# A gated delta scan on one core: two groups of matmuls and the products of a later chunk take other places in each step

**Profiler page.** The page is one execution under the profiler, slowest core; times in us unless marked ns, Lnnn a source line. Parts: engine busy times, 40 slices in busy tenths (PEclk is TensorE's granted clock), DMA queues, the critical chain, the costliest instruction groups (busy, mean ns, idle before and its releaser), DMA issues.

```text
span 3816.4 us, 56694 instructions
## 1 busy us (share of the span) xinstructions
PE 3333.0 (87%) x24667; PEld 2751.8 (72%) x24667; DVE 2303.4 (60%) x3149; ACT 988.7 (26%) x1464; POOL 416.9 (11%) x218
## 2 busy tenths in 40 slices
PE   7988797578887699999999887995888979999997
PEld 5777685367776377888888676783667768888885
DVE  5768475367775444444444565995555656666666
ACT  4543142121110222111111343112445311121122
POOL 2510053000000400000000122220000101111110
PEclk9998798589998699999999998997999989999998
DMA  4400254112111211111111212104000111111111
GB/s 135 131 28 10 67 165 129 35 31 36 29 36 44 94 66 28 50 50 50 50 50 50 77 39 72 45 28 96 1 1 3 54 57 49 45 56 45 46 54 61
DMA packets 261824, 209.29 MB, mean 55 GB/s; under 512 B 87001, under 2 KB 223976, under 8 KB 260936
## 3 DMA queue, kind: packets, MB, share of 16 engines
q1 hardware_dynamic: 247751, 180.50, 16.1%
q10 hardware_dynamic: 13824, 25.17, 2.1%
HBM read 172.84 MB, written 30.95 MB: 53 GB/s over the span
## 4 chain that ended last, share of the span: by engine, by line
PE 70%; DVE 17%; ACT 6%; DMA 2%; POOL 2%; SPq 2%; issue 2%; DVEq 0%; ACTq 0%; POOLq 0%
PE ps L1922 22%; PE ps L1937 15%; PE ps L1785 5%; PE ps L614 4%; PE ps L615 4%; PE ps L616 4%; PE ps L2599 2%; PE ps L1359 2%; PE ps L2577 2%; DVE s_Z L1528 2%; DVE s_tmp L1527 2%; DVE Yc L2506 2%; PE ps L669 1%; PE ps L2587 1%; SPq L1333 1%
## 5 line engine op out<-in xcount | busy, mean ns | idle before, releaser
L2895 DVE TENSOR_TENSOR H<-H,ps 128x1024 f32<-128x1024 f32 x256 | 312.6, 1221 | 182.5 <-PE ps L1937 175.7
L2087 DVE TENSOR_TENSOR fsum<-fsum,ps 128x1024 f32<-128x1024 f32 x168 | 205.1, 1221 | 311.6 <-PE ps L1937 309.4
L1937 PE MATMUL ps<-dh,hh 128*128 128x512 f32 x864 | 340.3, 394 | 17.9 <-DVE hl L1902 13.2
L1937 PE MATMUL ps<-dl,hh 128*128 128x512 f32 x864 | 338.9, 392 | 0.0
L1937 PE MATMUL ps<-dh,hl 128*128 128x512 f32 x864 | 338.9, 392 | 0.0
L1922 PE MATMUL ps<-hn_h,uh 128*128 128x512 f32 x704 | 275.6, 392 | 7.0 <-DVE ul L1626 4.6
L1922 PE MATMUL ps<-hn_l,uh 128*128 128x512 f32 x704 | 274.9, 391 | 0.0
L1922 PE MATMUL ps<-hn_h,ul 128*128 128x512 f32 x704 | 274.8, 390 | 0.0
L1922 PE MATMUL ps<-hx_h,uh 128*128 128x512 f32 x512 | 201.2, 393 | 7.8 <-DVE hx_l L1902 5.3
L1937 PEld LDWEIGHTS ps<-dh,hh 128*128 128x128 f32 x864 | 163.9, 190 | 55.9 <-DVE hl L1902 14.4
L1922 PE MATMUL ps<-hx_l,uh 128*128 128x512 f32 x512 | 201.1, 393 | 0.0
(11 more groups left out here) (473 smaller groups left out, 7734.2 us busy)
## 6 DMA issues: line engine op xcount, KB each, us to landing
aw<-in_w_ada_dram ACTq DMA_DIRECT2D x96, 256.0 KB, 2.9
uw<-in_w_mlp_dram SPq DMA_DIRECT2D x32, 512.0 KB, 4.2
dw<-in_w_mlp_dram SPq DMA_DIRECT2D x32, 512.0 KB, 5.2
uw<-in_ffn_gate_dram SPq DMA_DIRECT2D x22, 512.0 KB, 4.0
uw<-in_ffn_up_dram SPq DMA_DIRECT2D x22, 512.0 KB, 5.3
dw<-in_ffn_down_dram SPq DMA_DIRECT2D x22, 512.0 KB, 6.0
cw<-in_w_in_dram SPq DMA_DIRECT2D x20, 512.0 KB, 3.9
o_w<-in_w_out_dram SPq DMA_DIRECT2D x16, 512.0 KB, 13.5
```

The lines of the kernel that those rows point to most:

```text
L1937: mm = pe.e.matmul(ps[:, 2 * pair + hf, :], v[s][:, blk(t)], w[:, half(hf)], start=(m == 0), stop=(m == 2))
L2087: return dve.c.tensor_tensor(f, f, new, ALU.add) if g else dve.c.tensor_copy(f, new)
L2895: return dve.c.tensor_tensor(h, h, self.ps[:, 4 + 2 * (t % 2):6 + 2 * (t % 2), :], ALU.add)
```

**Old kernel.**

- three runs, median (lowest to highest): 3820.86 us (3817.68 to 3827.39)
- the profiled execution's own time: 3817.68 us
- its span: 3816.4 us
- PE busy: 3333.0 us (87%)
- VectorE busy: 2303.4 us (60%)
- ScalarE busy: 988.7 us (26%)
- GpSimd busy: 416.9 us (11%)

**Computes.**

```python
def rwkv7_scan(r, decay, k, v, kk, b, reverse):
    ...
    def step(S, inp):
        r_t, w_t, k_t, v_t, kk_t, b_t = inp
        sa = jnp.einsum('bhij,bhj->bhi', S, -kk_t)
        S = (S * w_t[:, :, None, :] + sa[..., None] * b_t[:, :, None, :]
             + v_t[..., None] * k_t[:, :, None, :])
        return S, jnp.einsum('bhij,bhj->bhi', S, r_t)

    S0 = jnp.zeros((B, H, N, N), r.dtype)
    _, y = lax.scan(step, S0, xs, reverse=reverse)
    return jnp.moveaxis(y, 0, 1)

y = (rwkv7_scan(r_h, heads(decay[:, :, 0]), k_h, v_h, kk, b_h, False)
     + rwkv7_scan(r_h, heads(decay[:, :, 1]), k_h, v_h, kk, b_h, True))
```

**Modification.** No operation is added or taken away. On PE, `tr` now stands ahead of `ss`, `ss` ahead of `p4`, and `yy` between `p4` and `l4`. The running sums move from even to odd u, with the exponentials; the same seven blocks are summed. On VectorE, `nm` and `mm` stand ahead of `S`, `scaled` follows `S` directly, `y` moves behind `t4`, and the products move from ahead of `scaled` to behind `xt`, just ahead of the substitution. The waits go along. SyncE's program is the same.

```diff
@@ rwkv_scan_pe
-                    if u % 2 and (u + 3) // 2 < NBLK:
-                        pe.wait_ge(act["Ei", (u + 3) // 2, d])
+                    if u % 2 == 0 and u // 2 + 1 < NBLK:
+                        pe.wait_ge(act["Ei", u // 2 + 1, d])
...
-            if u >= 0:
-                for d in range(2):
-                    pe.wait_ge(act["U", u, d])
...
-                    self.heads_pe(d, 3, CH, 0, ((lambda l, H: BKT[H, l, 1, :], v), (lambda l, H: BKT[H, l, 0, :], lambda l, H: self.U[H, l, :])), "ss", u, d)
-            if u >= 0:
-                for d in range(2):
-                    pe.wait_ge(dve["S", u, d])
-                    self.heads_pe(d, 3, CH, 0, ((lambda l, H: S[H, l, :], lambda l, H: AR[H, l, 1, :]), (v, lambda l, H: MM[H, l, 1, :]),
-                                                (lambda l, H: self.U[H, l, :], lambda l, H: NM[H, l, 1, :])), "yy", u, d)
             if n < NSUB:
...
                     tr.then_inc(*pe.one("tr", n, d))
+            if u >= 0:
+                for d in range(2):
+                    pe.wait_ge(act["U", u, d])
+                    if u:
+                        pe.wait_ge(dve["y", u - 1, d])
...
             if 0 <= m < NSUB:
...
                     self.heads_pe(d, 0, CH, 0, ((lambda l, H: NM_m[H, l, 0, :], lambda l, H: ZZ[H, l % 4, l // 4, 0, :]),), "p4", m, d)
+            if u >= 0:
+                for d in range(2):
+                    pe.wait_ge(dve["S", u, d])
...
             if 0 <= m < NSUB:
                 for d in range(2):
                     pe.wait_ge(dve["t4", m, d])
...
                     mm.then_inc(*pe.one("l4", m, d))
-            if u % 2 == 0 and (u + 4) // 2 < NBLK:
+            if u % 2 and (u + 3) // 2 < NBLK:
...
-                self.cum_pe((u + 4) // 2)
+                self.cum_pe((u + 3) // 2)
@@ rwkv_scan_act
-            if u % 2 == 0 and (u + 4) // 2 < NBLK:
-                exps((u + 4) // 2)
+            if u % 2 and (u + 3) // 2 < NBLK:
+                exps((u + 3) // 2)
@@ rwkv_scan_dve
+                if m < NSUB:
+                    for d in range(2):
+                        dve.wait_ge(dve["S", u, d])
+                        dve.e.tensor_tensor(Sn[:, L[d]], Sn[:, L[d]], rep_last(self.F[m % 3][:, L[d]], CH), ALU.mult).then_inc(*dve.one("scaled", m, d))
...
-            if u + 3 < NSUB:
-                products(u + 3)
-            if u >= 0 and m < NSUB:
-                for d in range(2):
-                    dve.e.tensor_tensor(Sn[:, L[d]], Sn[:, L[d]], rep_last(self.F[m % 3][:, L[d]], CH), ALU.mult).then_inc(*dve.one("scaled", m, d))
...
+            if u + 3 < NSUB:
+                products(u + 3)
             if n < NSUB:
                 self.substitute_dve(n)
```

More of the change, by code:

```diff
@@ L1409, in rwkv_scan_pe @@
                     self.heads_pe(d, 2, CH, 256, ((lambda l, H: XT[H, l, :], lambda l, H: self.Rn[H, l, :]),), "uu", u, d)
-            if u >= 0:
-                for d in range(2):
-                    pe.wait_ge(act["U", u, d])
-                    if u:
-                        pe.wait_ge(dve["y", u - 1, d])
-                    self.heads_pe(d, 3, CH, 0, ((lambda l, H: BKT[H, l, 1, :], v), (lambda l, H: BKT[H, l, 0, :], lambda l, H: self.U[H, l, :])), "ss", u, d)
-            if u >= 0:
-                for d in range(2):
-                    pe.wait_ge(dve["S", u, d])
-                    self.heads_pe(d, 3, CH, 0, ((lambda l, H: S[H, l, :], lambda l, H: AR[H, l, 1, :]), (v, lambda l, H: MM[H, l, 1, :]),
-                                                (lambda l, H: self.U[H, l, :], lambda l, H: NM[H, l, 1, :])), "yy", u, d)
             if n < NSUB:
@@ L1429, in rwkv_scan_pe @@
                     tr.then_inc(*pe.one("tr", n, d))
+            if u >= 0:
[3 more added lines that the diff above has]
+                        pe.wait_ge(dve["y", u - 1, d])
+                    self.heads_pe(d, 3, CH, 0, ((lambda l, H: BKT[H, l, 1, :], v), (lambda l, H: BKT[H, l, 0, :], lambda l, H: self.U[H, l, :])), "ss", u, d)
             if 0 <= m < NSUB:
@@ L1438, in rwkv_scan_pe @@
                     self.heads_pe(d, 0, CH, 0, ((lambda l, H: NM_m[H, l, 0, :], lambda l, H: ZZ[H, l % 4, l // 4, 0, :]),), "p4", m, d)
+            if u >= 0:
+                for d in range(2):
+                    pe.wait_ge(dve["S", u, d])
+                    self.heads_pe(d, 3, CH, 0, ((lambda l, H: S[H, l, :], lambda l, H: AR[H, l, 1, :]), (v, lambda l, H: MM[H, l, 1, :]),
+                                                (lambda l, H: self.U[H, l, :], lambda l, H: NM[H, l, 1, :])), "yy", u, d)
             if 0 <= m < NSUB:
@@ L1561, in rwkv_scan_dve @@
             n, m = u + 2, u + 1
-            if u >= 0:
-                S, Sn = self.S[u % 2], self.S[(u + 1) % 2]
-                for d in range(2):
-                    dve.wait_ge(pe["ss", u, d])
-                    dve.e.tensor_tensor(Sn[:, L[d]], S[:, L[d]], self.hb(d, 3), ALU.add).then_inc(*dve.one("S", u, d))
             if n < NSUB:
@@ L1573, in rwkv_scan_dve @@
             if u >= 0:
+                S, Sn = self.S[u % 2], self.S[(u + 1) % 2]
+                for d in range(2):
+                    dve.wait_ge(pe["ss", u, d])
+                    dve.e.tensor_tensor(Sn[:, L[d]], S[:, L[d]], self.hb(d, 3), ALU.add).then_inc(*dve.one("S", u, d))
+                if m < NSUB:
+                    for d in range(2):
+                        dve.wait_ge(dve["S", u, d])
+                        dve.e.tensor_tensor(Sn[:, L[d]], Sn[:, L[d]], rep_last(self.F[m % 3][:, L[d]], CH), ALU.mult).then_inc(*dve.one("scaled", m, d))
+            if 0 <= m < NSUB:
+                for d in range(2):
+                    dve.wait_ge(pe["p4", m, d])
+                    dve.e.tensor_tensor(self.T[:, L[d]], self.hb(d, 0), rep(self.lev_mask[:, 0, d], 4), ALU.mult).then_inc(*dve.one("t4", m, d))
+            if u >= 0:
                 for d in range(2):
```

**Estimate beforehand.** Bound in turn by SyncE's DMA chain through DRAM and the VectorE-TensorE ping-pong. +62 us in 15 steps, +3 in u = 14, and +13 less 3 for the clock made +75, put at 3895 us, range 3866 to 3935.

**Effect.** The edit cost 1.6% of the run time.

Slower. The changed kernel took 3884.0 us (median of 4 runs, 3876.6 to 3892.4), the one before 3820.8 us in the same comparison: a ratio of 1.0164, 95% interval 1.0148 to 1.0179. Forecast were 3895 us and +75; measured are +63.

A forecast was written before the change was run, and what follows sets the result against it.

The forecast's parts named there:

- the clock: TensorE falling to half clock behind the wait for `ZZ` every second step, 1.7 us each: +13 us, less 3 for earlier `ZZ`.
- `yy` on the path: Between `p4` and `l4` on TensorE: `yy` delays `l4` by its full 2.97 us per step, 4.7 with a clock fall.
- Products behind `xt`: On VectorE ahead of the substitution: products lose the cover of the `ZZ` load and cost their full 3.47 us.
- `tr` and `ss` at no cost: On TensorE ahead of `p4`: done by about +6, 2 us before `ZZ` is there, so cost 0.
- The running sums: In odd u, between `l4` and `p5`: same number, 3.65 us each; products' new wait for the exponentials costs 0.
- The 29.6 us: Step u = -1, without `yy`: `p4` at 7.19, then 1.21 + 8.46 + 3.47 + 9.26 us, together 29.6.
- The sum: The 15 steps between first and last substitution's copy: 471.7 us against 410.2, +62; +65 with u = 14, at full clock.
- No new wait on `N16` or the exponentials: At the substitution and products: `N16` lands at about +16.7, before the substitution at +21.20; exponentials end before `xt`, cost 0.
- Rival C: Larger loss: two clock falls behind `ZZ` in every step, +51 us on the +65, 3934 us; chance 15%.

The follow-up runs named there:

- the new order: Kernel before with `scaled` and products behind the masks, ahead of `t4`, `y` behind `t4`, TensorE `ss`, `tr`, `yy`, `p4`; 3810.9 us against 3821.3, ratio 0.9971.

**Why the prediction was right, and which step was mis-sized.**

The direction, the mechanism and the size hold; one term, the clock, does not. In the profile of the changed kernel the steps without sums (u = 0 to 12) take 30.18 us on average, forecast 30.46; those with sums 33.33, forecast 33.65; u = 13 takes 26.81, forecast 27.0.

- *`yy` on the path.* Right in kind, 2.57 us a step and not 2.97. The 2.97 ran from `yy`'s first matmul to `tr` and held a short wait for the second half of `S`; and of the 1.21 us between `p4` and `l4` about 0.2 had been a wait for `t4`, which `yy` now fills. I had said that nothing fits there for free.
- *Products behind `xt`.* From the end of `xt` to the substitution it is 3.6 us, 3.8 in steps with sums, forecast 3.47.
- *`tr` and `ss` at no cost.* True in the changed kernel, where `yy` comes after `ZZ` anyhow. But it is no free move: the second half of `S` started at +6.0 to +7.5 (u = 0 to 13), where I had `S` and `scaled` done by about +6, and with `yy` back in its place it costs 11 us of the scan.
- *The running sums.* Their exponentials cost nothing, as forecast. But in the changed kernel one sum more lies on the path, that of u = -1. The 29.6 us that I gave this step held it, and I did not name it as a cost of the move.
- *The clock.* This is the step that failed. I put +13 us on the path, for a fall behind the wait for `ZZ` in every second step. From `l4` to the end of `xt` it takes 5.34 us without sums and 8.60 with them in 13 of the 14 steps u = 0 to 13 (forecast 5.27 and 8.46), and `p4` to `l4` takes 3.78 in all: no fall is there. The falls that came (the steps have 0.83 to 0.91, where three steps of the kernel before had 1.00) lie in the masks, `tr` and `ss`, ahead of `p4`. I had taken the wait for `ZZ` as some 3 us; with `tr` and `ss` at half clock ahead of it, 0 to 2.4 us are left of it (1.3 on average), and no fall followed. That the shorter wait is the reason is likely, but no run tests it. Only u = -1 has half clock on the path, 1.8 us of the 2.3 by which it is longer than forecast (31.9 for 29.6): `p4` and `l4` lie in a fall that had begun ahead of the step. So of the +13 us 1.8 are there. One step more, u = 8, takes 1.2 us longer from `l4` to `xt`, at a granted clock of 1.00: TensorE pauses for 1 us in the middle of `l4`, for nothing that the profile shows.
- *The sum.* At full clock the 15 steps were forecast at +61.5 us. Less 5.6 for `yy`, plus 3 for the products, 1.4 for `l4` to `xt` (0.07 a step, 0.14 with sums), 1.8 for the clock and 1.2 for the pause, less 4 because `ZZ` lands at +7.99 on average and not at +8.28, that is 59.3; measured are 59.7. That +61.5 came so close is in part luck, since misses of 9.6 us down and of 7.4 up nearly cancel. Of the 12 us between the forecast +75 and the measured +63, the clock is 11.
- *No new wait on `N16` or the exponentials.* Right: the copy L1514 follows the products in all steps.

These are `p4` and the start of `l4` in u = -1, at half clock (`p4` takes 1.97 us and not 1.15), and the pause in the `l4` of u = 8:

```profile
806.07 1.97 PE L1359 MATMUL ps<-s_ZZ,s_NM 64*64 64x64 f32 x32 [2.85 <-DMA s_ZZ<-zd_dram]
807.83 0.48 PE L1446 MATMUL ps<-s_T,s_ZZ 64*64 64x64 f32 x4
...
1096.81 0.28 PE L1446 MATMUL ps<-s_T,s_ZZ 64*64 64x64 f32 x3 [1.02 <-issue]
```

Held against the kernel before in place of the forecast, the same 59.7 us look otherwise. The forecast took one step of the kernel before, with 1.21 us from `p4` to `l4` and full clock; its average is 2.10 us there, since in most steps `t4` stood behind `y` and the products, and 7 of the 14 steps had a fall between `l4` and `xt`.

| u = 0 to 13, changed less before | us |
|---|---|
| start of `p4` | -3.3 |
| `p4` to `l4` | +23.5 |
| `l4` to the end of `xt` | -7.8 |
| end of `xt` to the substitution | +40.3 |
| the step u = -1 (products 3.8, running sum and clock 3.7, a wait for `N16` gone) | +7.0 |

The loss is not the sum of what each part gives back alone: 48.3 (products) + 26.5 (`ss` and `yy`) is 75 us of a scan that lost 60. A move is hidden or not by whatever stands last beside it.

The Trainium skill ("TensorE: Matmul & The Clock Gate", "HAM oscillation — how this bites in real kernels") tells of a kernel in which TensorE waits for a DMA after each burst of matmuls, and each next burst starts at half clock. The trace agrees for the longer of the two waits: TensorE ran `tr` at half clock, after 6.29 us of waiting, in all steps u = 0 to 13. The wait ahead of `p4`, 2.4 us at most in these steps, was followed by no fall. Rival C, which put two falls behind `ZZ` in each step, is out.

**What to carry to other kernels.**

Ask of an in-order engine what it will do while a DMA is under way, and keep there work whose inputs are ready; the same instructions behind the last dependent operation cost their full time. A block on another engine that seems to have room between two steps of a ping-pong delays the second by all but the wait that was there. And price moves together: each alone said something else than the pair. Before a fall of the clock is priced, ask whether the wait that is to bring it will still be there: here `tr` and `ss` filled part of it.

**What the runs showed of the hardware.**

- A load of 512 KB (`sig`) issued just ahead of a store of 256 KB (`nm`) on the same queue delays the store: in the new order it landed 4.9 us after its issue on average, and 3.5 with `sig` moved away.
- One small DMA of `N16` (4 KB) costs SyncE 0.36 us to issue and GpSimd 0.61.
- A fall of the granted clock costs only where matmuls are on the path. The changed kernel has the lower clock (0.83 to 0.91 in the steps u = 0 to 13, for 0.83 to 1.00 before), but lost 1.8 us by it on its path; the kernel before lost 10 us between `l4` and `xt` in these steps.
